# Bringing each 1 MB unit of a weight stream in as two 512 KB column halves

## The edit

Each unit is issued as two transfers, one for the first 1,024 columns of its 128 rows and one for the rest, and each ring place has two semaphores. ScalarE waits for a half before it rounds that half; the `ada` sum waits for both. The layout in HBM and the order of the units stay.

```diff
-        raw_in = [sem(f"raw_in{i}") for i in range(RING)]
+        raw_in = [[sem(f"raw_in{i}_{hf}") for hf in range(2)] for i in range(RING)]
...
-                sp.dma_start(raw[:, s % RING, :, :], stream[s]).then_inc(raw_in[s % RING], 16)
+                for hf in range(2):
+                    sp.dma_start(raw[:, s % RING, 2 * hf:2 * hf + 2, :],
+                                 stream[s][:, HALF * hf:HALF * (hf + 1)]).then_inc(raw_in[s % RING][hf], 16)
...
             def round_unit(s, name, u):
                 w = W_OF[name, u]
-                act.wait_ge(raw_in[s % RING], 16 * (s // RING + 1))
                 for hf in range(2):
                     half = 2 * w + hf
+                    act.wait_ge(raw_in[s % RING][hf], 16 * (s // RING + 1))
...
             def ada_unit(s, m, t):
 
-                dve.wait_ge(raw_in[s % RING], 16 * (s // RING + 1))
+                for hf in range(2):
+                    dve.wait_ge(raw_in[s % RING][hf], 16 * (s // RING + 1))
```

## The computation

```python
c_act = jax.nn.silu(c)
mod = c_act @ w_ada[l] + b_ada[l]
shift1, scale1, gate1, shift2, scale2, gate2 = jnp.split(mod, N_MOD, axis=-1)
h = modulate(rms_norm(x, g_mix[l]), shift1, scale1)
proj = h @ w_in[l]                      # q, k, v, f_logit, u_g, v_g
...                                     # attention, spatial gating
mix = jnp.concatenate([attn, sgu], axis=-1) @ w_out[l]
x = x + gate1[:, None, :] * mix
h2 = modulate(rms_norm(x, g_ffn[l]), shift2, scale2)
ff = jnp.square(jax.nn.relu(h2 @ w_ff1[l])) @ w_ff2[l]
x = x + gate2[:, None, :] * ff
```

## The kernel as it stood

| | before |
|---|---|
| time, median of 3 runs | 808.25 us |
| profiled execution, slowest core | 808.2 us (all cores: 788.7 to 808.2 us) |
| TensorE matmul busy | 678.9 us (84%) |
| VectorE busy | 648.9 us (80%) |
| ScalarE busy | 423.4 us (52%) |
| moved by DMA | 259.12 MB in 36,216 packets, mean 321 GB/s |
| stream transfers | 240 of 1024 KB, median 14.0 us from issue to landing |
| ScalarE idle at the rounding until a unit landed | 214.1 us |
| VectorE idle at the `ada` sums until a unit landed | 36.0 us |
| chain that ended last | TensorE 47%, DMA 27%, VectorE 19%, ScalarE 4% |

### One profiled run, no edit

One profiled execution on the slowest core, in us unless ns is written; L12 is line 12 of the kernel. 1 busy time (PEld: TensorE's weight loads), 2 busy tenths in 40 slices (PEclk: granted clock), 3 DMA queues, 4 the chain that ended last, 5 costly groups with the idle time before them and its releaser, 6 DMA issues.

```text
span 808.2 us, 7557 instructions; the slowest of 8 cores (788.7 to 808.2 us)
## 1 busy us (share of the span) xinstructions
PE 678.9 (84%) x2820; PEld 530.8 (66%) x2820; DVE 648.9 (80%) x634; ACT 423.4 (52%) x583; POOL 88.7 (11%) x54
## 2 busy tenths in 40 slices
PE   5308688779958989989789995599999999999988
PEld 2306577557646667867577774488887778767766
DVE  2699787967598677886689879989978788788876
ACT  5422020316253225235586775577767777676664
POOL 1041341500000000000100003310110110100000
PEclk9757888777876989989899997699999999999999
DMA  8998998988999699979999999999999999999994
GB/s 262 345 341 277 334 319 302 324 288 290 324 339 369 241 287 346 315 275 314 323 348 341 332 312 335 337 329 345 347 332 342 335 349 339 339 335 342 344 333 196
DMA packets 36216, 259.12 MB, mean 321 GB/s; under 512 B 4042, under 2 KB 4298, under 8 KB 4819
## 3 DMA queue, kind: packets, MB, share of 16 engines
q1 hardware_dynamic: 35748, 256.55, 93.0%
q10 hardware_dynamic: 432, 2.10, 0.9%
HBM read 258.11 MB, written 0.52 MB: 320 GB/s over the span
## 4 chain that ended last, share of the span: by engine, by line
PE 47%; DMA 27%; DVE 19%; ACT 4%; issue 2%; SPq 1%; POOL 0%; ACTq 0%; POOLq 0%; DVEq 0%
DMA raw<-in_stream 27%; PE bank L1034 14%; PE bank L1036 13%; PE bank L1035 13%; DVE w_lo L726 8%; DVE raw L734 7%; ACT w_hi L413 3%; PE bank L1102 2%; PE bank L1230 1%; DVE xhat L759 1%; PE bank L1142 1%; PE bank L1195 1%; SPq L343 1%; PE bank L1214 0%; ACT sq L578 0%
## 5 line engine op out<-in xcount | busy, mean ns | idle before, releaser
L726 DVE TENSOR_TENSOR w_lo<-raw,w_hi 128x1024 fp32r<-128x1024 f32 x304 | 364.0, 1243 | 81.0 <-ACT w_hi L413 79.4
L413 ACT ACTIVATE w_hi<-raw 128x1024 fp32r<-128x1024 f32 x304 | 304.5, 1052 | 225.3 <-DMA raw<-in_stream 214.1
L1034 PE MATMUL bank<-w_hi,h_hi 128*128 128x512 f32 x608 | 259.6, 427 | 88.5 <-DVE w_lo L726 85.8
L1035 PE MATMUL bank<-w_hi,h_lo 128*128 128x512 f32 x608 | 251.6, 414 | 0.0
L1036 PE MATMUL bank<-w_lo,h_hi 128*128 128x512 f32 x608 | 250.9, 413 | 0.0
L734 DVE SCALAR_TENSOR_TENSOR raw<-raw,c_row 128x2048 f32<-128x2048 f32 x88 | 216.8, 2482 | 36.1 <-DMA raw<-in_stream 36.0
L1034 PEld LDWEIGHTS bank<-w_hi,h_hi 128*128 128x128 f32 x608 | 123.5, 203 | 127.9 <-issue 53.5
L1036 PEld LDWEIGHTS bank<-w_lo,h_hi 128*128 128x128 f32 x608 | 123.4, 203 | 27.5
L1035 PEld LDWEIGHTS bank<-w_hi,h_lo 128*128 128x128 f32 x608 | 124.1, 204 | 24.0
L1034 PE MATMUL bank<-w_hi,ff_hi 128*128 128x512 f32 x128 | 51.8, 405 | 4.3 <-DVE w_lo L726 4.1
L387 POOL TENSOR_TENSOR h_lo<-xhat,h_hi 128x512 fp32r<-128x512 f32 x16 | 42.8, 2705 | 112.2 <-ACT h_hi L419 112.2
(11 more groups left out here) (147 smaller groups left out, 470.5 us busy)
## 6 DMA issues: line engine op xcount, KB each, us to landing
raw<-in_stream SPq DMA_DIRECT2D x240, 1024.0 KB, 14.0
x_tok<-in_x SPq DMA_DIRECT2D x4, 1024.0 KB, 13.9
x<-in_x_own ACTq DMA_DIRECT2D x1, 1024.0 KB, 19.8
ws<-in_w_s_t ACTq DMA_DIRECT2D x1, 512.0 KB, 9.1
bs<-in_b_s ACTq DMA_DIRECT2D x1, 512.0 KB, 14.1
out<-y SPq DMA_DIRECT2D x2, 256.0 KB, 8.3
vecs<-in_vecs SPq DMA_DIRECT2D x1, 65.0 KB, 15.1
wf_raw<-in_w_f SPq DMA_DIRECT2D x1, 64.0 KB
```

The source lines that it names most:

```text
L413: act.activation(w_hi[:, half % HALVES, :, :], raw[:, s % RING, 2 * hf:2 * hf + 2, :], ACT.Copy).then_inc(w_rounded, 1)
L726: dve.tensor_tensor(w_lo[:, s % RING, 2 * hf:2 * hf + 2, :], raw[:, s % RING, 2 * hf:2 * hf + 2, :], w_hi[:, half % HALVES, :, :].bitcast( ...
L1034: pe.matmul(dst, lhsT=hi, rhs=wh, start=start, stop=False)
L1035: pe.matmul(dst, lhsT=lo, rhs=wh, start=False, stop=False)
```

## Expected

The stream was taken to set the pace in the second half (339 GB/s, 3.09 us a unit). 808.25 less 1.1 at the end and 1 earlier gave 806.2 us; predicted 806.5 us, range 800 to 818 us.

## On the chip

Slower: a run takes 3.8% more time than it did.

| | before | with the change |
|---|---|---|
| time, median | 809.71 us (4 runs, 807.88 to 814.69) | 843.39 us (4 runs, 837.29 to 864.33) |
| profiled execution, slowest core | 808.2 us | 835.6 us |
| ratio to before | | 1.0381, 95% interval 1.0304 to 1.0457 |

The change makes the kernel slower by 3.8%. The run of 864.33 us was disturbed (four cores at a granted clock of 0.82 to 0.84) and is not in the ratio.

A forecast was written before the change was run, and what follows sets the result against it.

The forecast's parts named there:

- I therefore expect no loss from the count of pieces in the long stretch.: Shared stretch: units take 3.09 us against 2.49 us undisturbed, so DMA engines have 0.6 us to spare; cost zero.
- With the queue full this does not bring the next unit sooner.: Full DMA queue: a transfer issued earlier only waits longer behind the others, so the earlier rounding gains nothing there.
- The predicted gain of 1.1 us at the end: Where TensorE last ran dry: the second half goes through ScalarE one rounding sooner, saving about 1.07 us.
- the 1 us before it: At the earlier changes between full and empty ring: perhaps another 1 us saved.
- The early stages: Before the second half: DMA share dips to 0.86 because ring places come free late; no cost was given.
- The way to slower: Shared memory serves 4 KB pieces at 8 KB pitch 2% worse: 15 us over 240 units, about 822 us; slower 0.25.

## Review

### Why the prediction was wrong

The prediction was 806.5 us with a range of 800 to 818 us, and gave 0.25 to slower. Measured were 843.39 us, ratio 1.0381 (1.0304 to 1.0457).

**The main cause.** Cutting the 8 KB rows in two makes each half a set of 4 KB pieces that lie 8 KB apart in HBM. The same kernel with each half in one run of 512 KB took 820.64 us (ratio 1.0113, 1.0080 to 1.0147), and with the rows 12 KB apart 821.85 us (1.0130, 1.0082 to 1.0178). So the pitch is about 2.6% of the 3.8% (1.0381 / 1.0113 = 1.0265), some 21 us. The other 1.1 to 1.4% come with 4 KB pieces at any of the placements that were run; one transfer a unit in place of two left them as they were (824.05 us, ratio 1.0140). At the pitch of 8 KB the 16 DMA engines of a core also fall apart: from the first to the last landing of one transfer it took 10.3 us in the feed-forward stretch (median) where it took 2.2 us before, and 4.3 us over the first 500 us where it took 1.7 us before and 2.4 us with halves in one run.

**Where the pitch costs.** In the traced executions, where the slowest core of the change was 18.5 us behind that with halves in one run (835.6 and 817.1 us), the loss falls in the first 150 MB: they took 487.4 us with the change and 471.1 us with halves in one run. The next 100 MB took 302.8 and 304.6 us, although the engines are farthest apart there. Over the 250 MB the engines were busy 4.3 us longer (770.1 - 765.8) and idle 10.2 us longer (20.2 - 10.0). ScalarE and VectorE wait for all 16 landings, so engines that drift apart would take from what the ring holds ahead. The kernel before with six places instead of seven took 834.04 us (ratio 1.0288, 1.0243 to 1.0334), 29.7 us of it in the first 150 MB and 2.3 us in the next 100. So one unit less ahead is dear early and nearly free late, which is the shape of the loss from the pitch. That the drift costs by this way is an inference from these two runs: no run made the engines drift without the pitch. What the memory does at that pitch stays open as well. At 8 KB each half touches only every second block of 4 KB, at 12 KB it does not, and the run with the rows 12 KB apart is all that speaks for this as the reason.

**"I therefore expect no loss from the count of pieces in the long stretch."** This step failed first. The prediction took 2.49 us a unit, the pace once others had finished, against 3.09 us in the shared stretch, and held that the DMA engines had 0.6 us to spare, in which more pieces would cost nothing. With the DMA share at 1.00, the windows show 3.17 us a unit for 3.09. An undisturbed piece of 8 KB takes 309 ns and one of 4 KB 159 ns, so the cut adds 9 ns for each 8 KB; a unit is 8 such pieces on each engine, and the second completion write adds 9 ns: 81 ns, the size of the loss in this stretch. The pieces of the kernel before show why the spare time did not take it up. Between 550 and 750 us, at a DMA share of 1.00, 70% of the 8 KB pieces still took their undisturbed 309 ns, and the mean was 384 ns: the waiting sits in the other 30%. With the change two 4 KB pieces took 394 ns there in the mean, 10 ns more. That the fixed cost is the whole of it is not shown. The landings at the undisturbed pace are only 0.04 us a unit later (2.53 us for 2.49), and a shared memory that serves 4 KB pieces a little more slowly would look alike. The Trainium skill, in "DMA: Bandwidth & Descriptors", section "Why small descriptors are slow (HBM only)", names a fixed overhead on each packet; this agrees in kind, with 9 ns for 8 KB measured here. Early in the kernel part of the cost was hidden: with halves in one run the engines were busy 30.0 us longer over 250 MB, but 16.6 us of that came out of their idle time, and the elapsed time rose by 13.4 us.

**"With the queue full this does not bring the next unit sooner."** This agrees with the runs: they show no clear gain from the earlier rounding. The change with ScalarE waiting for both halves took 846.57 us (ratio 1.0429, 1.0364 to 1.0494), not to be told from the change itself. The predicted gain of 1.1 us at the end, and the 1 us before it, are too small to be seen beside it.

**The early stages.** The prediction saw the DMA share of 0.86 between 250 and 300 us and named its cause, ring places that come free late, but it put no cost there. With one place less the DMA engines were idle 47.5 us over the first 250 MB for 26.6 us, and the kernel took 23 us longer. So the dips in the early stages are no room for transfers that land later, and it is in these stages that the 8 KB pitch lost its 16 us (487.4 - 471.1).

**The way to slower** was named rightly, the 4 KB pieces at a pitch of 8 KB, but mis-sized and put in the wrong place. It had 0.06 us for every unit and 822 us. The pieces alone, at the other placements, came to that total (0.08 to 0.11 us a unit in the second 100 MB, 821 to 824 us), and the pitch cost some 21 us more on top, early in the kernel. That 822 us is near the time of these other kernels is chance: it was meant for the pitch.

### What to carry to other kernels

In this kernel, with a DMA share near 1.00, cutting the transfers cost by the size and the place of the pieces and not by the number of transfers. Keep the contiguous piece, and if a transfer must be cut by columns, lay each part out in one run in HBM, or off a pitch of twice the piece. Do not cut it by partitions without measuring. Don't count the time that DMA engines stand behind a shared limit as room for more fixed cost. And before calling a dip of the DMA share slack, run the kernel with one ring place less: here that one place was worth 2.9%.

### What the runs showed of the hardware that was not expected

- Pieces of 4 KB at a pitch of 8 KB let the 16 DMA engines of a core drift 10 us apart within a transfer; at a pitch of 12 KB, or without a gap, it is 2 to 3.5 us (medians).
- A unit as two transfers of 64 partitions each, with whole 8 KB pieces, took 1055.22 us or more where the kernel with one transfer of 128 partitions takes 811.82 us: 214 to 260 GB/s most of the time at a DMA share of 1.00.
- Two transfers or one for the same 4 KB pieces made no difference (ratios 1.0113 and 1.0140, intervals overlapping).
- At a DMA share of 1.00 and 339 GB/s a core, 70% of the 8 KB pieces still took the 309 ns of an undisturbed piece, and the mean was 384 ns.
